# A three-branch decoder trunk on eight cores: the outputs of the S5 branch computed by 32-row products over four positions, with their tables reordered in DRAM

## The chip, the cores and the metric

The kernel runs on the 8 cores of one Trainium2 chip. Each core computes one prompt sequence (2048 positions) and 16 of the 128 sample rows, 2064 columns together. The cores exchange nothing. The time is the device time of the slowest core in microseconds.

## The reference

A trunk of two layers. What matters of a layer:

```python
h = rmsnorm(x, g1) * (1 + sc1) + sh1
pu, pv, ps, pga, pgb = split(h @ w_in)            # 1024 -> 5 x 1024
v = rmsnorm(gelu(pv), g_v)
y_a = gelu(pu) * (tril(W_s) mixed over 128 positions of v + b)
# S5: 64 channel groups of 16, each with 64 complex diagonal states
h_t = a_bar * h_{t-1} + b_bar @ ps_t ;  y_t = Re(C h_t) + D * ps_t
z = gelu(y);  y_b = z * sigmoid(z @ w_glu + b_glu)
x = x + gt1 * ((sigmoid(pga) * y_a + sigmoid(pgb) * y_b) @ w_out)
h = rmsnorm(x, g2) * (1 + sc2) + sh2
x = x + gt2 * (relu(h @ w_ff1) ** 2 @ w_ff2)      # 1024 -> 4096 -> 1024
```

## The kernel before

Features lie on the 128 partitions (8 tiles of 128, index k or m), positions along the free dimension: 2048 prompt columns in order of (block b, position i in 8, chunk c), and 16 sample columns. Every projection is a loop over column tiles of 416 or 400 (`TT`) and feature tiles, eight matmuls to a unit (`project`, L346 and L347). PE takes the eight PSUM banks in turn (`Banks.take`), and waits for the engine that empties the one it wants.

The program of each engine is written out by hand, in order. The stages of a layer on PE are S (the input of S5), `states` (L474, 32-row products of the S5 input tables), V, U with the mixing products, GA, GB, the S5 output (`s5_out`), GLU, OUT, the norm and the feed-forward part. Weight loads are issued by POOL in the order of `SEQ`, three slots deep; each load waits until the last reader of its slot is through (`freed`). Each set of 1024 x 512 weights is two DMAs with a cast.

**The scan.** Over the 256 stretches of eight positions the states are advanced by VectorE (DVE) as a generator, `scan`: first 31 steps of local sums, then a short pass over eight blocks, then 31 steps that leave the states 1 to 31. A step has three parts (one to a `yield`); `advance(chain, n)` runs n of them between other work. Before U it has run 66 parts, in each half of U 16, in GA 40, then the rest, stopped for the diagonals of the first two kernel tables. ScalarE (ACT) copies each state into `Hst` as bf16 (`state_copy`), interleaved with the GA and GB evacuations.

**The S5 output.** For each feature tile k, `kernel_of` makes eight lag matrices of 16 x 16 per group from the table of k (`tc`, loaded into a weight slot). `kernel_evac` on ACT copies lags 1 to 7 in four pieces, and `kernel_diag` on DVE writes lag 0 with D in four pieces, both into the block-diagonal 128 x 128 matrices `KTx`, which POOL has set to zero. `within` then forms, for pairs b of positions, the causal products of the eight positions (L565: 20 products of 128 x 128 a tile, 512 or 256 columns), and L587 adds what the states bring (64 products 128 x 32, four column groups side by side). ACT's GELU writes the result back into `bA` at its place (L1150). L598 and L604 do the same for the 16 sample columns, L1155 is their GELU. Six of the (k, b) banks are filled before the last state is there. GLU waits for the last GELU of the stage.

**SP's queue.** SP issues, per layer and in this order: the mixing matrices, h0 (L1800), gv16 (L1802, once the sample states are multiplied), the store of the sample states ss_o (L1804), the store gv_o, the store of the last states, and the loads of x for the residual. In layer 1 the first are preceded by the stores of x and the 4 MB load of the input tables (`gwtab`). The tables `tctab` are computed on chip and stored to DRAM by ACT's queue (and two by SP) ahead of layer 0's `states`, those of layer 1 during the feed-forward part of layer 0.

**V and the store.** V's values are written into `vtm`, which from the ninth position block on lies over `h0f` and `Ssm`, the source of ss_o. In `v_stage` ACT waits, at block 8 of the first half, for `ss_st`, the landing of that store.

## Time and profile before

| | |
|---|---|
| median of 3 runs (lowest, highest) | 2055.17 us (2052.17, 2178.89) |
| the profiled execution's own time | 2054.78 us |
| its span, slowest of the 8 cores (lowest) | 2053.2 us (2039.0) |
| PE busy | 1926.4 us, 94% |
| DVE, ACT, POOL busy | 60%, 45%, 8% |
| chain that ended last, share of PE | 75% |
| L346, 128x416 matmuls, mean of one | 342 ns |
| DMA ss_o, issue to landing | 3.4 us |
| weight DMA w_in, 512 KB, issue to landing | 10.1 us |
| tctab load, 640 KB, issue to landing | 4.2 us |

Busy times of PE count matmuls whose ends are modelled, so a duration of one matmul is more than the distance between two that follow one another. In the rows below a merged line gives the start of the first instruction, the time from there to the end of the last, and how many there are. In the lists of DMA queues the share is that of 16 engines over the window.

### The profile page before, as it was taken

Reading aid. Unit: us, or ns where it says so; the run is one execution under the profiler, and the core shown is the slowest. Engines: PE = TensorE matmul, PEld = TensorE weight load, DVE = VectorE, ACT = ScalarE, POOL = GpSimd, SP = SyncE. Lnnn points to the kernel's source line nnn. Section 1 sums busy time; section 2 is a strip of 40 time slices with the busy share of each in tenths; the row PEclk is TensorE's granted clock in tenths of the full one; section 3 lists DMA queues with packets and bytes.
Section 4 is the critical chain, followed back from the end, with each engine's and each line's share of the span. In section 5 each row is a group of like instructions: output and inputs, shape, how many; then the busy total and the mean of one; then the engine's idle time right before and its main releaser. Section 6 shows DMA issues by size and latency. Waiting matters only on the chain.

```text
span 2053.2 us, 38289 instructions; the slowest of 8 cores (2039.0 to 2053.2 us)
## 1 busy us (share of the span) xinstructions
PE 1926.4 (94%) x13577; PEld 1063.7 (52%) x13608; DVE 1233.3 (60%) x2671; ACT 922.7 (45%) x1871; POOL 156.0 (8%) x203
## 2 busy tenths in 40 slices
PE   1687999999999999999999899998999999999997
PEld 0244445554555555555555544554555555555554
DVE  6877888962664475576462588885366324343457
ACT  3865743454466334334066584445437530302113
POOL 1001101001000111011000100100000000000000
PEclk9889999999999999999999999999999999999998
DMA  9734544317541566776446321201753142222114
GB/s 182 165 102 95 66 60 57 63 56 145 91 112 27 84 107 120 124 134 112 74 144 163 55 43 22 42 26 59 153 123 82 21 63 42 42 41 37 27 21 166
DMA packets 156459, 171.87 MB, mean 84 GB/s; under 512 B 7728, under 2 KB 151216, under 8 KB 156144
## 3 DMA queue, kind: packets, MB, share of 16 engines
q0 software_dynamic: 91728, 99.40, 31.9%
q1 hardware_dynamic: 33184, 51.76, 7.9%
q10 hardware_dynamic: 31360, 18.26, 3.4%
q8 instruction: 113, 1.85, 0.4%
q14 instruction: 74, 0.61, 0.1%
HBM read 225.32 MB, written 32.96 MB: 126 GB/s over the span
## 4 chain that ended last, share of the span: by engine, by line
PE 75%; DVE 13%; issue 6%; ACT 3%; DMA 3%; DVEq 0%; POOL 0%; ACTq 0%; POOLq 0%; SPq 0%
PE ps L346 55%; PE ps L347 8%; DVE sb_arena L1267 8%; PE ps L494 3%; PE ps L565 3%; PE ps L587 2%; PE ps L474 2%; DVE sb_bB L1267 1%; DMA sb_wts<-w_ada 1%; PE ps L368 1%; DMA sb_wts<-w_in 1%; PE ps L357 1%; ACT sb_hb L1004 1%; DVE sb_bB L1502 1%; ACT sb_arena L669 0%
## 5 line engine op out<-in xcount | busy, mean ns | idle before, releaser
L346 PE MATMUL ps<-sb_hb,sb_wts 128*128 128x416 bf16 (+2 forms) x4461 | 902.0, 342 | 30.2 <-DVE sb_bA L1360 13.8
L346 PEld LDWEIGHTS ps<-sb_hb,sb_wts 128*128 128x128 bf16 x4480 | 432.2, 99 | 382.0 <-issue 50.3
L1334 DVE SCALAR_TENSOR_TENSOR sb_x<-ps,sb_mod,sb_x 128x416 f32<-128x416 f32 (+1 forms) x400 | 248.2, 642 | 161.4 <-PE ps L347 160.6
L346 PE MATMUL ps<-sb_bA,sb_wts 128*128 128x416 bf16 (+1 forms) x1680 | 332.3, 338 | 1.3 <-ACT sb_bA L1155 1.3
L346 PE MATMUL ps<-sb_bB,sb_wts 128*128 128x416 bf16 (+1 forms) x1680 | 332.3, 338 | 0.9 <-DVE sb_x L1334 0.9
L1039 ACT ACTIVATE sb_tb<-ps 128x416 bf16<-128x416 f32 (+1 forms) x320 | 157.1, 514 | 340.4 <-PE ps L347 320.7
L346 PEld LDWEIGHTS ps<-sb_bB,sb_wts 128*128 128x128 bf16 x1680 | 164.2, 98 | 129.6 <-issue 1.2
L346 PEld LDWEIGHTS ps<-sb_bA,sb_wts 128*128 128x128 bf16 x1680 | 163.8, 98 | 129.1 <-issue 1.5
L347 PE MATMUL ps<-sb_hb,sb_wts 128*128 128x416 bf16 (+3 forms) x640 | 218.1, 341 | 0.1
L1004 ACT ACTIVATE sb_hb<-sb_x 128x416 bf16<-128x416 f32 (+1 forms) x200 | 95.5, 535 | 173.4 <-DVE sb_x L1334 153.1
L1267 DVE TENSOR_TENSOR sb_arena<-sb_arena,sb_s5c 128x1024 f32<-128x1024 f32 (+2 forms) x152 | 150.3, 997 | 14.7 <-DVE sb_arena L1267 0.5
L1267 DVE TENSOR_TENSOR sb_bB<-sb_tb 128x416 bf16<-128x416 bf16 (+1 forms) x160 | 58.6, 373 | 139.2 <-ACT sb_tb L1039 138.9
L1267 DVE TENSOR_TENSOR sb_bA<-sb_tb 128x416 bf16<-128x416 bf16 (+1 forms) x160 | 59.0, 373 | 129.8 <-ACT sb_tb L1039 128.9
L1267 DVE TENSOR_TENSOR sb_aux<-sb_x,sb_aux 128x416 f32<-128x416 f32 (+1 forms) x160 | 89.4, 587 | 60.8 <-ACT sb_hb L1026 34.5
L494 PE MATMUL ps<-sb_wts,sb_hb 128*128 128x512 bf16 x500 | 113.4, 387 | 1.7 <-ACT sb_x L1053 0.6
L669 ACT ACTIVATE sb_aux<-sb_arena,sb_msk 128x256 bf16<-128x256 f32 x144 | 61.4, 496 | 100.3 <-DVE sb_arena L820 84.2
L1026 ACT ACTIVATE sb_hb<-sb_aux,sb_mod 128x416 bf16<-128x416 f32 (+1 forms) x160 | 101.3, 714 | 10.9 <-DVE sb_aux L1267 10.3
L1267 DVE TENSOR_TENSOR sb_arena<-sb_arena 128x448 f32<-128x448 f32 (+3 forms) x160 | 89.1, 563 | 16.2 <-DVE sb_arena L1267 0.9
L1267 DVE TENSOR_TENSOR sb_arena<-sb_x,sb_arena 128x512 f32<-128x512 bf16 x124 | 85.8, 692 | 12.9
L347 PEld LDWEIGHTS ps<-sb_hb,sb_wts 128*128 128x128 bf16 x640 | 63.1, 99 | 51.9 <-issue 2.3
L1267 DVE TENSOR_TENSOR sb_bB<-sb_bB,sb_tb 128x416 bf16<-128x416 bf16 (+2 forms) x240 | 87.7, 366 | 1.1 <-ACT sb_tb L1112 1.0
L1118 ACT ACTIVATE sb_x<-sb_arena 128x512 bf16<-128x512 f32 x64 | 42.5, 664 | 101.2 <-DVE sb_arena L1267 100.9
(158 smaller groups left out, 1740.8 us busy)
## 6 DMA issues: line engine op xcount, KB each, us to landing
sb_wts<-w_ff POOLq DMA_DIRECT2D x64, 512.0 KB, 8.5
sb_wts<-w_ada POOLq DMA_DIRECT2D x48, 512.0 KB, 10.2
sb_wts<-w_in POOLq DMA_DIRECT2D x40, 512.0 KB, 10.1
sb_x<-xT SPq DMA_DIRECT2D x8, 1664.0 KB, 18.8
sb_wts<-tctab POOLq DMA_DIRECT2D x16, 640.0 KB, 4.2
xs<-sb_x SPq DMA_DIRECT2D x4, 1664.0 KB, 6.2
sb_x<-xs SPq DMA_DIRECT2D x4, 1664.0 KB, 18.9
yT<-sb_x SPq DMA_DIRECT2D x4, 1664.0 KB, 6.2
```

The costliest lines, as they stand in the source:

```text
L346: h.matmul(bank[:, 0:tn], lhsT=wts[:, s, k, 128 * mm:128 * mm + 128], rhs=bufk(src, k, t0, tn), start=(k == 0), stop=False)
L347: h.matmul(bank[:, 0:tn], lhsT=wts[:, s, 7, 128 * mm:128 * mm + 128], rhs=bufk(src, 7, t0, tn), start=False, stop=True).then_inc(mm_done.s ...
L474: ins = h.matmul(bq[q][:, 256 * ri:256 * ri + 256].rearrange("p (b c) -> p b c", b=16), lhsT=GW[p, k, 7 - j, ri, :], rhs=place(k, j, 1)[p, ...
L494: ins = h.matmul(bank[:], lhsT=hb[:, k * NT + i * 128:k * NT + i * 128 + 128], rhs=wts[:, s, k, :], start=(k == 0), stop=(k == 7))
L565: h.matmul(bank[:, 256 * (lo - 2 * b):512].rearrange("p (i b c) -> p i b c", i=n, b=16), lhsT=KTx[:, k % 4, tau, :], rhs=place(k, lo - tau ...
L669: return h.activation(out=out, in_=in_, func=AF.Identity, scale=msk[:, col:col + 1])
L1004: done(h.activation(out=bufk(hb, k, t0, tn), in_=xt(ti)[:, k, :], func=AF.Square), ("sq", N, ti, k))
L1026: done(h.activation(out=bufk(hb, k, t0, hc), in_=tmp[(8 * j + k) % 3][:, 0:hc], func=AF.Identity, scale=mod[:, sc + k, 0:1], bias=mod[:, s ...
L1039: done(h.activation(out=slot[:, 0:tn], in_=pst_of[name, l, m, ti][:, 0:tn], func=AF.Relu), (name, l, m, ti))
L1118: done(h.activation(out=Hst[:, :, :, :, i, :].rearrange("p g r a w -> p (g r a) w"), in_=now.rearrange("p (n w) -> p n w", w=2), func=AF.C ...
L1267: done(h.tensor_tensor(out=out, in0=in0, in1=in1, op=op), key)
L1334: done(h.scalar_tensor_tensor(out=x[:, m, 0:hc], in0=p[:, 0:hc], scalar=mod[:, gate + m, 0:1], in1=x[:, m, 0:hc], op0=ALU.mult, op1=ALU.ad ...
```

## The change

- **Products.** `within` now works on 32 rows (one strip q of 32 channels) by 128 columns: for each strip, the 128 output rows of a bank are four positions of the strip's 32 channels (B is the half of the eight positions). Each tile k has 48 such products of 256 columns, four strips in turn, and takes four banks at once. The states add 16 full 128 x 128 products. `KTs` holds one 128 x 352 table a tile, lags along the columns, three zero lags first, so one copy of ACT and one diagonal of DVE make it.
- **Back to channels.** The GELU writes `z_by_pos`, which is by position. From there 16 copies of 32 partitions x 512 a tile bring it into `bA`: ACT makes two (`strip_to(k, 0 or 1, 0)`), DVE the other 14 (`to_channels`). Five tiles of `z_by_pos` lie in `hb`, which is free after GB.
- **Tables.** The output products need a table with the lags of one (strip, real or imaginary) side by side. SP copies `tctab` to a second DRAM tensor with eight DMAs (runs of 32 bf16 at the source, of 288 at the destination) and one plain copy, right after h0 in each layer, once the tables are stored. POOL's table loads read that tensor and wait for all nine.
- **GLU.** Its first half's weights are loaded into `hb` behind table 3 and leave the weight sequence. Its first column tile runs feature by feature over four banks, each waiting for the strips of that feature.
- **Scan.** One part runs while ACT takes V's root, one before U, four between U's halves, and within U the parts follow all units but the 16-column ones. `state_copy` runs six units earlier in GA and GB, and the copies of states 30 and 31 are no longer after GB.
- POOL sets only the zero lags of `KTs` to zero, and the identity is 32 wide.

```diff
-        seq += [("GLU", l, 0), ("ada", l, 10), ("GLU", l, 1), ("OUT", l, 0), ("OUT", l, 1)]
+        seq += [("ada", l, 10), ("GLU", l, 1), ("OUT", l, 0), ("OUT", l, 1)]
...
+    tr_d = dscratch("tcperm", [DEPTH, 8, 128, 2560], BF16)
...
-    KTx = aux_b.rearrange("p (s t m) -> p s t m", s=4, t=8)
+    KTs = aux_b[:, 0:1408].rearrange("p (s c) -> p s c", s=4)
...
+    z_by_pos = hb[:, 1024:11264].rearrange("p (s q n) -> p s q n", s=5, q=4)
+    wglu0 = hb[:, 12288:16384].rearrange("p (k n) -> p k n", k=8)
...
+    def strip_to(k, q, i):
+        return place(k, 0, 8)[32 * q:32 * q + 32, i::4, :, :]
+
+    def strip_from(k, q, i):
+        return z_by_pos[32 * i:32 * i + 32, k % 5, q, :].rearrange("p (i b c) -> p i b c", i=2, b=16)
...
-            return (t[:, 0:2304].rearrange("p (t q r m) -> p t q r m", t=9, q=4, r=2),
+            return (t[:, 0:2304].rearrange("p (q r t m) -> p t q r m", t=9, q=4, r=2),
...
-        def within(l, k, b):
-
-            bank = banks.take(e, act_done, ("z", l, k, b))
+        def within(l, k):
+
+            zb = [banks.take(e, act_done, ("z", l, k, q)) for q in range(4)]
             e.wait_ge(act_done, act_done.at(("kt", l, k)))
             e.wait_ge(dve_done, dve_done.at(("ktd", l, k)))
-            for tau in range(2 * b + 2):
-                lo = max(tau, 2 * b)
-                n = 2 * b + 2 - lo
-                h.matmul(bank[:, 256 * (lo - 2 * b):512].rearrange("p (i b c) -> p i b c", i=n, b=16), lhsT=KTx[:, k % 4, tau, :],
-                         rhs=place(k, lo - tau, n), start=(tau == 0), stop=(tau == 0), skip_group_check=(tau > 0))
-            return bank
+            for B in range(2):
+                for j in range(4 * B + 4):
+                    lag = 32 * (3 + 4 * B - j)
+                    for q in range(4):
+                        p = slice(32 * q, 32 * q + 32)
+                        first = B == 0 and j == 0
+                        h.matmul(zb[q][:, 256 * B:256 * B + 256].rearrange("p (b c) -> p b c", b=16), lhsT=KTs[p, k % 4, lag:lag + 128],
+                                 rhs=place(k, j, 1)[p, 0, :, :], start=first, stop=first, skip_group_check=not first, tile_position=(32 * q, 0))
+            return zb
...
         def s5_out(l, s0):
             s = s0
-
-
-            s_next = kernel_of(l, 1)
-            yb = {(0, b): within(l, 0, b) for b in (3, 2, 1, 0)}
-            for b in (3, 2):
-                yb[1, b] = within(l, 1, b)
             for k in range(8):
                 W, _ = tc_view(s)
-                for b in (3, 2, 1, 0):
-                    if (k, b) not in yb:
-                        yb[k, b] = within(l, k, b)
-                    e.wait_ge(act_done, act_done.at(("state", l, 31)))
-                    for i2 in range(2):
+                Wc = wts[:, s, :, :].rearrange("p k n -> p (k n)")[:, 0:2304].rearrange("p (c n) -> p c n", c=8)
+                zb = within(l, k)
+                if k < 7:
+                    s_next = kernel_of(l, k + 1)
+                e.wait_ge(act_done, act_done.at(("state", l, 31)))
+                for q in range(4):
+                    for B in range(2):
                         for ri in range(2):
-                            for q in range(4):
-                                p = slice(32 * q, 32 * q + 32)
-                                ins = h.matmul(yb[k, b][p, 256 * i2:256 * i2 + 256], lhsT=W[:, 2 * b + i2 + 1, q, ri, :],
-                                               rhs=Hst[:, 4 * k + q, ri, :, :, :].rearrange("p a i w -> p a w i"),
-                                               start=False, stop=False, skip_group_check=True, tile_position=(0, 32 * q))
-                    ins.then_inc(mm_done.sem, mm_done.one(("y", l, k, b)))
-
-                    if b == 3 and 0 < k < 7:
-                        s_next = kernel_of(l, k + 1)
+                            ins = h.matmul(zb[q][:, 256 * B:256 * B + 256], lhsT=Wc[:, 2 * q + ri, 32 * (4 * B + 1):32 * (4 * B + 5)],
+                                           rhs=Hst[:, 4 * k + q, ri, :, :, :].rearrange("p a i w -> p a w i"),
+                                           start=False, stop=False, skip_group_check=True)
+                    ins.then_inc(mm_done.sem, mm_done.one(("y", l, k, q)))
...
-            s = weights(("GLU", l, half))
+            s = weights(("GLU", l, 1)) if half else None
+            if half == 0:
+                e.wait_ge(glu_ld, glu_ld.at(l))
             for ti in UP:
                 t0, tn = TT[ti]
+                if half == 0 and ti == 0:
+                    bs = [banks.take(e, act_done, ("GLU", l, m, 0)) for m in range(4)]
+                    for k in range(8):
+                        e.wait_ge(dve_done, dve_done.at(("zc", l, k)))
+                        e.wait_ge(act_done, act_done.at(("zc", l, k)))
+                        for m in range(4):
+                            ins = h.matmul(bs[m][:, 0:tn], lhsT=wglu0[:, k, 128 * m:128 * m + 128], rhs=bufk(bA, k, t0, tn),
+                                           start=(k == 0), stop=(k == 7))
+                            if k == 7:
+                                ins.then_inc(mm_done.sem, mm_done.one(("GLU", l, m, 0)))
...
-                if n >= 9 and n % 3 == 0:
-                    state_copy(l, n // 3 - 3)
+                if n >= 3 and n % 3 == 0:
+                    state_copy(l, n // 3 - 1)
...
-                if n % 2 and n + 20 * half < 39:
-                    state_copy(l, 11 + 10 * half + n // 2)
+                if n % 2 and (half == 0 or n > 1):
+                    state_copy(l, 13 + 9 * half + n // 2)
...
-            e.wait_ge(pool_done, pool_done.at(("zero", l)))
-            for q in range(4):
-                p = slice(32 * q, 32 * q + 32)
-                done(h.activation(out=KTx[p, k % 4, 1:8, 32 * q:32 * q + 32], in_=kt_bank[l, k][p, 32:256].rearrange("p (t m) -> p t m", t=7),
-                                  func=AF.Copy), ("kt", l, k))
+            if k > 3:
+                e.wait_ge(mm_done, mm_done.at(("y", l, k - 4, 4)))
+            else:
+                e.wait_ge(mm_done, mm_done.at(("mix", l, 7, 4)))
+            done(h.activation(out=KTs[:, k % 4, 128:352], in_=kt_bank[l, k][:, 32:256], func=AF.Copy), ("kt", l, k))
...
+                    kernel_evac(l, k + 1)
+                for q in range(4):
+                    e.wait_ge(mm_done, mm_done.at(("y", l, k, q)))
+                    if k > 4:
+                        e.wait_ge(dve_done, dve_done.at(("zc", l, k - 5)))
+                    if q > 1:
+                        own(("z", l, k, q - 2))
+                        done(h.activation(out=strip_to(k, q - 2, 0), in_=strip_from(k, q - 2, 0), func=AF.Copy), ("zc", l, k))
+                    done(h.activation(out=z_by_pos[:, k % 5, q, :], in_=pst_of["z", l, k, q][:, :], func=AF.Gelu_apprx_tanh), ("z", l, k, q))
...
-                if n % 5:
+                if ti < 4:
...
+            done(h.scalar_tensor_tensor(out=KTs[:, k % 4, 96:128], in0=ident32[:], scalar=vec_sb[:, l, 64 + k:65 + k],
+                                        in1=kt_bank[l, k][:, 0:32], op0=ALU.mult, op1=ALU.add), ("ktd", l, k))
+
+        def to_channels(l, k):
             for q in range(4):
-                p = slice(32 * q, 32 * q + 32)
-                done(h.scalar_tensor_tensor(out=KTx[p, k % 4, 0, 32 * q:32 * q + 32], in0=ident[p, 32 * q:32 * q + 32],
-                                            scalar=vec_sb[p, l, 64 + k:65 + k], in1=kt_bank[l, k][p, 0:32], op0=ALU.mult, op1=ALU.add),
-                     ("ktd", l, k))
+                for i in range(1 if q < 2 else 0, 4):
+                    e.wait_ge(act_done, act_done.at(("z", l, k, q)))
+                    done(h.tensor_copy(out=strip_to(k, q, i), in_=strip_from(k, q, i)), ("zc", l, k))
...
-            v_finish(l)
+            v_finish(l, chain)
+            advance(chain, 1)
             u_half(l, 0, chain)
             mod_due()
+            advance(chain, 4)
...
-            advance(chain, 24)
-            kernel_diag(l, 1)
             advance(chain, 1000)
-            for k in range(2, 8):
-                kernel_diag(l, k)
+            for k in range(8):
+                if k < 7:
+                    kernel_diag(l, k + 1)
+                to_channels(l, k)
...
-                for i in range(2):
-                    e.wait_ge(tab_st[i], tab_st[i].at(("tc", l)))
-                e.wait_ge(late_st, late_st.at("x"))
-                h.dma_start(out=wts[:, s, :, :].rearrange("p k n -> p (k n)")[:, 0:2560], in_=tc_d[l, b]).then_inc(w_ld[s].sem, w_ld[s].dma(key))
+                e.wait_ge(perm_st, perm_st.at(l))
+                h.dma_start(out=wts[:, s, :, :].rearrange("p k n -> p (k n)")[:, 0:2560], in_=tr_d[l, b]).then_inc(w_ld[s].sem, w_ld[s].dma(key))
...
-                h.memset(aux_b, 0.0).then_inc(pool_done.sem, pool_done.one(("zero", l)))
+                h.memset(KTs[:, :, 0:96], 0.0).then_inc(pool_done.sem, pool_done.one(("zero", l)))
...
+            if key == ("tc", l, 3):
+                w = wsrc(("GLU", l, 0)).rearrange("(k p) n -> p k n", p=128)
+                for j in range(2):
+                    h.dma_start(out=wglu0[:, 4 * j:4 * j + 4, :], in_=w[:, 4 * j:4 * j + 4, :]).then_inc(glu_ld.sem, glu_ld.dma(l))
...
             h.dma_start(out=h0f, in_=h0_d[l]).then_inc(h0_ld.sem, h0_ld.dma(l))
+            for i in range(2):
+                e.wait_ge(tab_st[i], tab_st[i].at(("tc", l)))
+            e.wait_ge(late_st, late_st.at("x"))
+            for c in range(8):
+                h.dma_start(out=tr_d[l, :, :, 288 * c:288 * c + 288].rearrange("k p n -> (k p) n"),
+                            in_=tc_d[l, :, :, 0:2304].rearrange("k p (t c m) -> c (k p) t m", c=8, t=9)[c]).then_inc(perm_st.sem, perm_st.dma(l))
+            h.dma_start(out=tr_d[l, :, :, 2304:2560], in_=tc_d[l, :, :, 2304:2560]).then_inc(perm_st.sem, perm_st.dma(l))
             e.wait_ge(mm_done, mm_done.at(("ssm", l, 3)))
             h.dma_start(out=gv16, in_=gvb[l]).then_inc(gv_ld.sem, gv_ld.dma(l))
...
```

## Rows read from the trace of the kernel before

**Rows 1.** Timeline (start us, us, engine line op xcount [idle before]): edges of the two output stages.

```profile
436.80 4.06 PE L565 MATMUL ps<-sb_bA,sb_aux 128*128 128x512 bf16 x20
...
496.40 1.39 PE L346 MATMUL ps<-sb_bA,sb_wts 128*128 128x416 bf16 x7 [0.66 <-ACT sb_bA L1155]
...
1401.79 4.06 PE L565 MATMUL ps<-sb_bA,sb_aux 128*128 128x512 bf16 x20
...
1465.03 1.39 PE L346 MATMUL ps<-sb_bA,sb_wts 128*128 128x416 bf16 x7 [0.66 <-ACT sb_bA L1155]
```

**Rows 2.** Timeline of PE: one turn of the steady part of the stage.

```profile
460.44 1.79 PE L565 MATMUL ps<-sb_bA,sb_aux 128*128 128x512 bf16 x8
462.16 0.64 PE L587 MATMUL ps<-sb_x,sb_wts 128*32 128x256 bf16 x16
...
467.53 1.79 PE L565 MATMUL ps<-sb_bA,sb_aux 128*128 128x512 bf16 x8
```

**Rows 3.** Stretch of layer 0's output stage: busy us of each engine, clock, DMA share, GB/s.

```profile
core 2: us, PE busy (x) PEld busy (x) DVE busy (x) ACT busy (x) POOL busy (x), PEclk, DMA share, GB/s
436.40:496.40 60.00, 56.08 (x801) 27.54 (x801) 12.23 (x39) 32.43 (x75) 6.76 (x12) 1.00 0.42 100
```

**Rows 4.** Timeline: products of 32 rows in the stage `states` of layer 1.

```profile
1135.42 9.57 PE L474 MATMUL ps<-sb_bA,sb_bB 32*128 32x256 bf16 x335
```

**Rows 5.** ACT: four GELUs in the timeline, and the table evacuations as a group.

```profile
447.83 2.06 ACT L1150 ACTIVATE sb_bA<-ps 128x512 bf16<-128x512 f32 x4
...
L1143 ACT ACTIVATE sb_aux<-ps 32x224 bf16<-32x224 f32 x64 | 22.0, 344 | 1.2
```

**Rows 6.** DVE's one-source instructions by line: duration ns min/median/max, first and last start.

```profile
L1411 DVE CAST sb_arena<-sb_x x2: 420/422/423, 187.5 to 1160.9; 128x512 f32<-128x512 bf16 x2
...
L1439 DVE COPY sb_arena<-sb_arena x12: 224/226/3023, 323.1 to 1305.6; 128x64 f32<-128x64 f32 x12
```

**Rows 7.** Timeline of DVE: two scan steps' first parts, and the stop for a diagonal.

```profile
432.59 1.23 DVE L1267 TENSOR_TENSOR sb_arena<-sb_arena,sb_s5c 128x1024 f32<-128x1024 f32 x1
...
435.51 1.23 DVE L1267 TENSOR_TENSOR sb_arena<-sb_arena,sb_s5c 128x1024 f32<-128x1024 f32 x1
...
440.88 1.07 DVE L1546 SCALAR_TENSOR_TENSOR sb_aux<-sb_ident,sb_vec_sb,ps 32x32 bf16<-32x32 f32 x4 [2.55 <-ACT sb_aux L1143]
```

**Rows 8.** SP's queue in the timeline, and h0's landing in 1099 to 1135 us.

```profile
186.20 0.36 SPq L1804 DMA_DIRECT2D ss_o<-sb_x  x1
...
1099.45 0.35 SPq L1800 DMA_DIRECT2D sb_x<-h  x1
...
sb_x<-h SPq DMA_DIRECT2D x1, 512.0 KB, 12.1
```

**Rows 9.** Timeline of ACT: V's GELU of block 15, first half, both layers.

```profile
214.50 0.60 ACT L1075 ACTIVATE sb_x<-ps 128x512 bf16<-128x512 f32 x1 [0.52 <-PE ps L494]
...
1187.47 0.60 ACT L1075 ACTIVATE sb_x<-ps 128x512 bf16<-128x512 f32 x1 [0.52 <-PE ps L494]
```

**Rows 10.** DMA queues in 2.6:2.8 (core 0), 3:4, 150:160, 1140:1160 us: packets, MB, share.

```profile
q1 hardware_dynamic: 237, 0.02, 89.0%
...
q1 hardware_dynamic: 598, 0.06, 63.5%
...
q10 hardware_dynamic: 2080, 1.05, 36.7%
...
q0 software_dynamic: 2087, 2.07, 72.1%
```

**Rows 11.** Last tables stored (line's span; landing in 157 to 164 us); first table's reader.

```profile
L718 ACTq DMA_DIRECT2D tctab<-sb_arena x8: 366/366/385, 108.8 to 160.2; - x8
...
tctab<-sb_arena ACTq DMA_DIRECT2D x1, 512.0 KB, 5.9
...
408.11 0.40 PE L551 MATMUL ps<-sb_wts 128*32 128x256 bf16 x8
```

**Rows 12.** Timeline: a POOL memset and the DVE copy beside it.

```profile
322.46 3.54 POOL L1741 MEMSET sb_aux<- 128x4096 bf16 x1
...
323.07 3.02 DVE L1439 COPY sb_arena<-sb_arena 128x64 f32<-128x64 f32 x1
```

More of the change, by code:

```diff
@@ L262, in build_once @@
     late_st = sig("late_st")
+    perm_st = sig("perm_st")
+    glu_ld = sig("glu_ld")
     gw_ld = sig("gw_ld")
@@ L344, in project @@
         def project(bank, s, mm, src, t0, tn, key):
+            w = wglu0 if s is None else wts[:, s, :, :]
             for k in range(7):
-                h.matmul(bank[:, 0:tn], lhsT=wts[:, s, k, 128 * mm:128 * mm + 128], rhs=bufk(src, k, t0, tn), start=(k == 0), stop=False)
-            h.matmul(bank[:, 0:tn], lhsT=wts[:, s, 7, 128 * mm:128 * mm + 128], rhs=bufk(src, 7, t0, tn), start=False, stop=True).then_inc(
+                h.matmul(bank[:, 0:tn], lhsT=w[:, k, 128 * mm:128 * mm + 128], rhs=bufk(src, k, t0, tn), start=(k == 0), stop=False)
+            h.matmul(bank[:, 0:tn], lhsT=w[:, 7, 128 * mm:128 * mm + 128], rhs=bufk(src, 7, t0, tn), start=False, stop=True).then_inc(
                 mm_done.sem, mm_done.one(key))
@@ L597, in s5_out @@
                     e.wait_ge(dve_done, dve_done.at(("ktd", l, k + 1)))
-                h.matmul(ys[:, 256:272], lhsT=KTx[:, k % 4, 0, :], rhs=bA[:, k * NT + 2048:k * NT + 2064], start=(k == 7), stop=(k == 7),
-                         skip_group_check=(k < 7))
                 e.wait_ge(h0b_ld, h0b_ld.at(l))
+                for q in range(4):
+                    p = slice(32 * q, 32 * q + 32)
+                    h.matmul(ys[p, 256:272], lhsT=KTs[p, k % 4, 96:128], rhs=bA[p, k * NT + 2048:k * NT + 2064], start=(k == 7), stop=(k == 7),
+                             skip_group_check=(k < 7), tile_position=(32 * q, 32 * q))
                 for ri in range(2):
@@ L1139, in kernel_evac @@
             e.wait_ge(mm_done, mm_done.at(("kt", l, k)))
-            e.wait_ge(pool_done, pool_done.at(("zero", l)))
-            for q in range(4):
-                p = slice(32 * q, 32 * q + 32)
-                done(h.activation(out=KTx[p, k % 4, 1:8, 32 * q:32 * q + 32], in_=kt_bank[l, k][p, 32:256].rearrange("p (t m) -> p t m", t=7),
-                                  func=AF.Copy), ("kt", l, k))
+            if k > 3:
[3 more added lines that the diff above has]
+            done(h.activation(out=KTs[:, k % 4, 128:352], in_=kt_bank[l, k][:, 32:256], func=AF.Copy), ("kt", l, k))
         def s5_out(l):
             for k in range(8):
-                for b in (3, 2, 1, 0):
-                    e.wait_ge(mm_done, mm_done.at(("y", l, k, b)))
-                    done(h.activation(out=place(k, 2 * b, 2), in_=pst_of["z", l, k, b][:].rearrange("p (i b c) -> p i b c", i=2, b=16),
-                                      func=AF.Gelu_apprx_tanh), ("z", l, k, b))
-                    if b == 3 and 0 < k < 7:
-                        kernel_evac(l, k + 1)
+                if k < 7:
+                    kernel_evac(l, k + 1)
+                for q in range(4):
+                    e.wait_ge(mm_done, mm_done.at(("y", l, k, q)))
[5 more added lines that the diff above has]
+                    done(h.activation(out=z_by_pos[:, k % 5, q, :], in_=pst_of["z", l, k, q][:, :], func=AF.Gelu_apprx_tanh), ("z", l, k, q))
                 e.wait_ge(mm_done, mm_done.at(("y", l, k, 4)))
@@ L1478, in mask_matrices, with v_finish @@
             tt(wsm[:], wsm[:], tmask[:].unsqueeze(1).to_broadcast([128, 4, 128]), ALU.mult, ("wsm", l))
-        def v_finish(l):
+        def v_finish(l, chain):
             e.wait_ge(act_done, act_done.at(("vq", l, 1, 16)))
@@ L1488, in v_finish @@
             for hh in range(4):
[L1489 removed]
+                done(h.tensor_scalar(out=WI[:, hh, :], in0=ident32[0:16, 0:16], scalar1=vec_sb[0:16, l, 92 + hh:93 + hh], scalar2=vrs[0:16, 16:17],
                                      op0=ALU.mult, op1=ALU.mult), ("WI", l))
@@ L1552, in glu_stage @@
             n0 = n_tb[0]
+            own(("zc", l, 7))
+            e.wait_ge(act_done, act_done.at(("zc", l, 7)))
+            e.wait_ge(act_done, act_done.at(("zs", l, 7)))
             for n in range(42):
@@ L1645, in _ @@
             mod_due()
-            v_finish(l)
+            v_finish(l, chain)
+            advance(chain, 1)
             u_half(l, 0, chain)
             mod_due()
+            advance(chain, 4)
             u_half(l, 1, chain)
```

19 lines of the change are left out of this document (9 added, 10 removed).

## The prediction

> **What bounds the kernel now.** I read the page first: TensorE (PE) is busy 94% of the span and holds 75% of the chain that ended last (the table of the page). Work taken off PE is therefore worth its time, if what feeds PE keeps up. The chain names two lines of the S5 output, L565 and L587, so I read its two stages in the timeline. From the first kernel product to the first GLU product they last from 436.8 to 496.4 and from 1401.8 to 1465.0 us [rows 1]. One turn k of the steady part starts at 460.44, the next at 467.53, 7.09 us apart [rows 2], and PE is 56.1 of 60 us busy while DVE is busy 12.2 and ACT 32.4 [rows 3]. DVE and ACT have room to give, PE has none.
>
> Then I read what the change leans on elsewhere: the SP queue, which gets nine new DMAs per layer, and what stands behind them there.
>
> **PE in a turn.** Before, the kernel part streams 36 blocks of 256 columns and the state part 64 products that run four side by side, 16 blocks: 52 blocks. Seven 416-column matmuls take 1.39 us, of which the last one's own 0.34 [rows 1], so 0.175 each; a block is 0.108 us, 5.6 in all. The other 1.49 of 7.09 us are the table product, the sample products and nine changes of tile shape. After: 48 products of 32 rows, and 16 full ones. Products of 32 rows by 256 columns, four row groups round robin, exist: 335 of them in 9.57 us, 28.6 ns each [rows 4]. So 48 x 28.6 ns = 1.37, 16 x 0.108 = 1.72, and of the 1.49, as five of nine changes stay, 0.83. PE's turn is 3.9 us; with all 1.49 it would be 4.6.
>
> **ACT in a turn.** Four GELUs of 128x512 take 2.06 us [rows 5]. The four 32x224 evacuations at 344 ns [rows 5] become one of 128x224; I take 0.35. Two strip copies are new; 32x512 costs a lane as much as a GELU does, 0.51 each. With the sample GELU about 3.6 us: under PE.
>
> **DVE in a turn.** New are 14 copies of 32x512 bf16 from partition strip i to strip q, and one diagonal instead of four. No such copy is in the trace. From below: a 128x64 copy, 0.226 us; from above: a cast of 512 elements, bf16 to f32, 0.422 [rows 6]. I take 0.30: nearer the first, for the cast writes twice the bytes. Between two instructions that change the strip 31 ns pass (four diagonals of 244 ns in 1.07, [rows 7]), so 14 x 0.33 + 0.3 = 4.9 us. DVE is the new bound of a turn; its ends are 3.9 (level with PE) and 6.6.
>
> **Start and end of the stage.** The scan step of 2.92 us (432.59 to 435.51, [rows 7]) is what PE waits for at the start: a diagonal at 440.88 after 2.55 idle, 1.07 long, then one step, puts state 31 at 444.9. Six parts of steps, two whole steps, move into V's end and U, 5.8 us, and the stop for the second diagonal goes, 3.6: 435.5, before PE is through with GB. In U they take DVE time that waits now; I cost them at nothing, and if that cover were gone they'd cost their own 5.8 us. What is late next is PE's first turn: products 1.4, table 0.4, states 0.4, a table load of ACT 1.3 and the GELU, some 4.2 us from 436.8. Then eight turns of DVE, 39.2, then the last row of GLU products, 0.7: 480.9. GLU's first four units now run feature by feature, so they're done by then; before they were done at 496.4 + 32 x 0.175 = 502.0. Gain in layer 0: 21.1. Layer 1: 1401.8 + 4.2 + 39.9 = 1445.9 against 1470.6: 24.7. **Together 46 us.** With a DVE turn of 6.6 it is 19, with 3.9 it is 62. GLU's first weights load behind table 3 and have some 20 us to land in hb, dead after GB; the smaller POOL memset frees 3 us of DVE in GA, costed at nothing.
>
> **The reorder, and the queue it stands in.** Each layer, SP issues eight DMAs from DRAM to DRAM whose source runs are 32 bf16 = 64 bytes: 8 x 1024 x 9 = 73,728 runs, 4,608 for each of 16 engines, and one plain copy. Behind them on SP stand the load gv16 and the store ss_o. ACT waits for ss_o before V's ninth unit, as V's values overwrite its source. PE then fills the eight banks that units 1 to 8 gave back, and stops after unit 16: at 214.5 in layer 0 and 1187.5 in layer 1 [rows 9]. Now ss_o is issued at 186.20 [rows 8] and is nowhere near.
> The price of a 64-byte run is what no row shows. From below: at full share, 237 packets of 68 bytes (cT) in 0.2 us, 12.0 ns each (0.890 x 3.2 us / 237). From above: the 512-byte stores of tables, 28.2 ns (0.367 x 160 / 2080). The same 68-byte load over a whole us, with another queue in between, 17.0 ns (0.635 x 16 / 598) [rows 10]. I take 17.0, as the reorder too shares the engines: 78.3 us; ends 55 and 130. A gain isn't possible, it is added traffic.
> The Trainium skill (DMA: Bandwidth & Descriptors, Specifications) says that transfers below 512 bytes go through a read-modify-write. The rows, 68 bytes cheaper than 512, don't show it for a load; if it held for stores of 64 bytes into DRAM, the sum would go by the upper end.
> Layer 0: the tables are stored at 160.2 + 5.9 = 166.1 [rows 11]; 78.3; four weight DMAs share the engines, 14.4 (0.721 x 20, [rows 10]); ss_o's own 3.4: it lands at 262.2, **47.7** after 214.5. Layer 1: h0 is issued at 1099.45 and lands 12.1 later behind the 4 MB of gwtab, which shows that the queue keeps its order [rows 8]; 1111.6 + 78.3 + 14.4 + 3.4 = 1207.7, **20.2** after 1187.5. Nothing later makes this up, PE being the bound behind V: 68 us. At 12.0 ns 25 and 0; at 28.2 ns 99 and 72. The first reordered table is wanted at 408.1 [rows 11], which even the upper end meets.
>
> **Sum.** Against the profiled execution's own 2054.8 us (the median of the runs shown, 2055.2, is 0.4 more): 2054.8 - 46 + 68 = 2077 us. About 2%, 41 us, is what a measurement of this kernel tells from no change.
>
> **The rivals.**
> *Slower: the reorder is much longer.* One mechanism, the store ss_o behind it, in V. Each ns per run costs 4.6 us in each layer, 9.2 together, so from 19 ns the kernel is slower by over 2% (2096). At 28.2 ns: 2054.8 - 46 + 171 = 2180. For it: two sides in DRAM, short runs, eight cores at once, and a queue that must make 73,728 descriptors. Against: the 12 and 17 ns. Chance 0.35.
> *Faster: V doesn't wait.* The short runs are read ahead and cost under 8 ns, or the reorder ends before V's stop: 2054.8 - 46 = 2009. Against it stands that no packet in these rows is under 12 ns. Chance 0.14.
> *DVE's copies meet POOL.* A copy that began at 323.07 beside a POOL memset of 322.46 to 326.0 took 3.02 us instead of 0.226 and ended with it [rows 6, 12]. POOL issues weight and table DMAs 6.8 us long in the stage [rows 3], 8.3 with GLU's; if each holds a copy up, 17 us for both layers: 2094, and more if POOL's loads wait in turn. The Trainium skill (SBUF — State Buffer, Who interferes with whom) makes the pair of ports that the two engines share an exclusive lock; the trace agrees for a memset, and no row has a copy beside a DMA issue. Chance 0.08.
> *The change doesn't do what it says:* the four row groups don't overlap with K = 32 read from KTs. The row of 28.6 ns speaks against it; it would be 4 us more a turn, so 2120. Chance 0.03.
> The forecast itself, 12 to 19 ns: 0.40, own range 2034 to 2096.
>
> **Range and chances.** 2012 to 2155: below, the case without a wait; above, 25.5 ns per run. Under 2014 some 0.15, over 2096 some 0.39, the rest 0.46.
>
> **What would show it.** A turn of S5 of 4.9 us with DVE full, PE and ACT not; a strip copy of 0.30. PE's stop in V from 214 to about 262 in layer 0, and ACT's ninth V GELU waiting for the DMA ss_o. SP's queue: nine issues, gv16 and ss_o long after them. State 31 copied before GB ends. I am wrong if V runs through, if the reorder goes on into U (then the slower case), or if turns last over 6 us.

## The result, and the profile after

The changed kernel's profiled execution took 2087.25 us, and its undisturbed executions stand to those of the kernel before as 1.0173 (95% interval 1.0157 to 1.019): 35 us slower, within the 2% band. The median over all five of its executions is 2241.63 us, because three of them ran with one die at a lower clock; such executions are left out of the ratio and of all times that follow. (The kernel before had five executions too, with a median of 2055.17 us.) The forecast was 2077.

PE was the bound before and still is, but it is busy 31 us less and the span is 32 us longer. The page of the profile after, busy us and share of each engine, and the chain that ended last:

```profile
span 2085.6 us, 38078 instructions; the slowest of 8 cores (2073.6 to 2085.6 us)
PE 1895.4 (91%) x13336; PEld 1063.5 (51%) x13336; DVE 1284.2 (62%) x2847; ACT 928.3 (45%) x1855; POOL 150.5 (7%) x203
...
PE 70%; SPq 9%; DVE 7%; DMA 6%; ACT 4%; issue 3%; ACTq 0%; DVEq 0%; POOL 0%; POOLq 0%
```

"SPq 9%" is new: a queue stands in the chain. I followed it through V. SP's queue in the timeline (start, us, line, what, how many), both layers:

```profile
161.89 76.79 SPq L1839 DMA_DIRECT2D tcperm<-tctab  x8
238.72 8.55 SPq L1841 DMA_DIRECT2D tcperm<-tctab  x1
...
248.21 0.37 SPq L1845 DMA_DIRECT2D ss_o<-sb_x  x1
...
1130.64 85.27 SPq L1839 DMA_DIRECT2D tcperm<-tctab  x8
...
1225.37 0.37 SPq L1845 DMA_DIRECT2D ss_o<-sb_x  x1
```

ss_o was issued at 186.20 before [rows 8] and is now issued at 248.21. ACT's ninth GELU of V, in the timeline of ACT, and PE's last V product and what it waited for, in that of PE:

```profile
253.64 0.60 ACT L1097 ACTIVATE sb_x<-ps 128x512 bf16<-128x512 f32 x1 [48.65 <-DMA ss_o<-sb_x]
...
1230.77 0.60 ACT L1097 ACTIVATE sb_x<-ps 128x512 bf16<-128x512 f32 x1 [19.36 <-DMA ss_o<-sb_x]
```

```profile
199.64 17.86 PE L506 MATMUL ps<-sb_wts,sb_hb 128*128 128x512 bf16 x82
254.38 1.03 PE L511 MATMUL ps<-sb_wts,sb_hb 128*16 128x128 bf16 x32 [36.88 <-ACT sb_x L1097]
...
1231.51 1.03 PE L511 MATMUL ps<-sb_wts,sb_hb 128*16 128x128 bf16 x32 [7.59 <-ACT sb_x L1097]
```

Two things are to be seen: ACT's wait is longer than PE's, as PE has eight banks to fill before it stops, and only PE's 44.5 us (36.88 + 7.59) cost time.

Where the rest went comes from the first starts of each stage on PE in the two timelines (lengths in us; V without the stop; S5 to the end of GLU's first four units):

| stage | before | after | difference |
|---|---|---|---|
| states, layers 0 and 1 | 25.1, 22.7 | 31.1, 29.0 | +12.3 |
| V without the stop | 60.0, 58.2 | 62.4, 61.3 | +5.5 |
| the stop in V | 0, 0 | 36.9, 7.6 | +44.5 |
| U, GA, GB | 191.8, 185.4 | 194.2, 189.8 | +6.8 |
| S5 | 65.2, 68.8 | 50.5, 50.5 | -33.0 |

The sum is +36. The states of layer 0 begin 3.0 us earlier than before, which I have not explained, and what lies between and behind these stages differs by less than 1 us; the spans differ by 32.4. The start of that stage in PE's timeline, before and after:

```profile
159.88 5.60 PE L474 MATMUL ps<-sb_bA,sb_bB 32*128 32x256 bf16 x192 [2.76 <-DVE sb_bA L1360]
...
156.91 10.76 PE L486 MATMUL ps<-sb_bA,sb_bB 32*128 32x256 bf16 x316 [3.19 <-DVE sb_bA L1383]
```

The expectations of runs 1 to 3 put states at +9.3 in place of +12.3: they took the start of layer 0's stage from a timeline row that its window had cut off. And the table compares the slowest core of each run, core 2 before and core 0 after. The medians of the eight cores are 25.5 and 18.2 us before, 31.2 and 28.9 after, so by the medians states costs 16 us more, and not 12. The S5 stage of layer 0 in PE's timeline, from its first turn to GLU's first units [rows 1, 2 before]:

```profile
481.55 1.49 PE L580 MATMUL ps<-sb_bA,sb_aux 32*128 32x256 bf16 x48
...
487.62 0.19 PE L607 MATMUL ps<-sb_bA,sb_aux 32*32 32x16 bf16 x4 [2.32 <-DMA sb_hb<-h]
...
503.35 0.62 PE L563 MATMUL ps<-sb_wts 128*32 128x256 bf16 x8 [3.24 <-DMA sb_wts<-tcperm]
503.90 3.59 PE L596 MATMUL ps<-sb_x,sb_wts 128*128 128x256 bf16 x16
...
516.65 1.49 PE L580 MATMUL ps<-sb_bA,sb_aux 32*128 32x256 bf16 x48
...
518.40 1.99 PE L596 MATMUL ps<-sb_x,sb_wts 128*128 128x256 bf16 x16
521.32 0.19 PE L607 MATMUL ps<-sb_bA,sb_aux 32*32 32x16 bf16 x4 [0.93 <-DVE sb_aux L1568]
...
521.59 1.49 PE L580 MATMUL ps<-sb_bA,sb_aux 32*128 32x256 bf16 x48
...
531.17 0.86 PE L629 MATMUL ps<-sb_bA,sb_hb 128*128 128x416 bf16 x4 [0.88 <-DVE sb_bA L1575]
```

The last turn that DVE limits is 516.65 to 521.59, 4.94 us; 48 products of 32 rows take 1.49. But one turn, with the wait of 3.24 for a table and the 16 products that take 3.59 us instead of 1.99 behind it, is 10.35 (497.37 to 507.72). Layer 1 has the same turn with a wait of 5.99. DVE's side, the group of strip copies, and its timeline beside those two turns:

```profile
L1575 DVE COPY sb_bA<-sb_hb 32x512 bf16<-32x512 bf16 x224 | 66.6, 297 | 14.7 <-ACT sb_hb L1179 7.8
...
511.55 4.40 DVE L1575 COPY sb_bA<-sb_hb 32x512 bf16<-32x512 bf16 x14 [0.54 <-ACT sb_hb L1179]
515.99 0.25 DVE L1568 SCALAR_TENSOR_TENSOR sb_aux<-sb_ident,sb_vec_sb,ps 128x32 bf16<-128x32 f32 x1
516.26 4.63 DVE L1575 COPY sb_bA<-sb_hb 32x512 bf16<-32x512 bf16 x14
```

### The profile page after: what moved, and what is told of

Its sections match the earlier page's. It is cut to its first block, busy times and chain, and to the rows that moved or that the text cites. A ratio compares the mean times of both kernels' runs of the same rounds, so it can differ in the third digit from the quotient of the medians.

```text
span 2085.6 us, 38078 instructions; the slowest of 8 cores (2073.6 to 2085.6 us)
## 1 busy us (share of the span) xinstructions
PE 1895.4 (91%) x13336; PEld 1063.5 (51%) x13336; DVE 1284.2 (62%) x2847; ACT 928.3 (45%) x1855; POOL 150.5 (7%) x203
## 3 DMA queue, kind: packets, MB, share of 16 engines
q8 instruction: 111, 1.82, 0.4%
## 4 chain that ended last, share of the span: by engine, by line
PE 70%; SPq 9%; DVE 7%; DMA 6%; ACT 4%; issue 3%; ACTq 0%; DVEq 0%; POOL 0%; POOLq 0%
PE ps L358 55%; PE ps L359 8%; SPq L1839 8%; PE ps L506 3%; DMA sb_wts<-w_in 1%; DMA sb_wts<-w_ada 1%; DMA sb_wts<-tcperm 1%; PE ps L380 1%; DVE sb_bB L1526 1%; DVE sb_arena L842 1%; DVE sb_bA L1575 1%; SPq L1841 1%; DVE sb_arena L1290 1%; PE ps L596 1%; PE ps L369 1%
## 5 line engine op out<-in xcount | busy, mean ns | idle before, releaser
L358 PE MATMUL ps<-sb_hb,sb_wts 128*128 128x416 bf16 (+3 forms) x4480 | 902.4, 342 | 35.8 <-DVE sb_bA L1383 14.9
L358 PE MATMUL ps<-sb_bA,sb_wts 128*128 128x416 bf16 (+1 forms) x1400 | 276.9, 338 | 0.0
L359 PE MATMUL ps<-sb_hb,sb_wts 128*128 128x416 bf16 (+3 forms) x640 | 218.1, 341 | 0.0
L358 PEld LDWEIGHTS ps<-sb_bA,sb_wts 128*128 128x128 bf16 x1400 | 136.5, 98 | 106.5
L506 PE MATMUL ps<-sb_wts,sb_hb 128*128 128x512 bf16 x512 | 118.6, 396 | 0.6 <-ACT sb_x L1075 0.4
L506 PEld LDWEIGHTS ps<-sb_wts,sb_hb 128*128 128x128 bf16 x512 | 51.6, 101 | 66.2 <-issue 10.9
```

The source lines that it names most:

```text
L358: h.matmul(bank[:, 0:tn], lhsT=w[:, k, 128 * mm:128 * mm + 128], rhs=bufk(src, k, t0, tn), start=(k == 0), stop=False)
L359: h.matmul(bank[:, 0:tn], lhsT=w[:, 7, 128 * mm:128 * mm + 128], rhs=bufk(src, 7, t0, tn), start=False, stop=True).then_inc(mm_done.sem, m ...
L506: ins = h.matmul(bank[:], lhsT=hb[:, k * NT + i * 128:k * NT + i * 128 + 128], rhs=wts[:, s, k, :], start=(k == 0), stop=(k == 7))
```

## The experiments

Theory: three parts of the change cost what S5 wins: the queue order, the reorder's traffic beside states, and GLU's load ahead of the tables. Rivals stand in each expectation. The lines of a diff are shortened where a comment stands. Each time is a median of 3 to 5 executions, with the interval of the ratio to the kernel before on the same chip (medians of 2053 to 2055 us).

**1. The nine issues behind ss_o.**

```diff
-            for c in range(8): h.dma_start(out=tr_d[l, ...)   # and the ninth
             e.wait_ge(mm_done, mm_done.at(("ssm", l, 3)))
             h.dma_start(out=gv16, in_=gvb[l])
             e.wait_ge(dve_done, dve_done.at(("ssm", l, 3)))
             h.dma_start(out=ss_o[l], in_=Ssm)
+            for c in range(8): h.dma_start(out=tr_d[l, ...)   # and the ninth
```

> The nine issues that reorder the tables stand on SP behind those of gv16 and ss_o, nothing else differs from the changed kernel. Theory of the queue order: the small runs cost time only because ss_o stands behind them, so V's stop (36.9 + 7.6 = 44.5 us) goes, and the gaps of states with them, as the traffic starts only when states is over (-9.3): 2087.3 - 44.5 - 9.3 = 2033.5 us. Rival, the traffic itself: the same gaps and slower clock go with the small runs into V and U, where they now lie: 2087.3 - 44.5 = 2043 us or more, with more issue gaps of PE in V and U than the changed kernel has. Third: the reorder now ends too late or holds up V's and U's weights: over 2050.

2045.13 us, 0.994 (0.9918 to 0.9962): 42 us less than the changed kernel, some 10 us below the kernel before, which is clear of the noise but within the 2% band, and nearer the second forecast. Neither forecast had what the waits of the slowest core show in U (engine line waited for: total us, times, longest):

```profile
PE ps L523 <- DVE sb_bB L1526: 12.1, 1, 12.1
...
DVE sb_bB L1526 <- DMA gv_o<-sb_bB: 18.7, 1, 18.7
```

The store gv_o stands behind the nine issues now and is issued at 300.59 (in run 6 below at 254.52), and DVE must not overwrite its source in U's fifth block. The same error was made once more, one place down the queue. On all eight cores DVE waits for gv_o. On cores 1 and 7, with spans of 2016 us, the store is issued at 278.60 and 277.10, DVE waits 9.2 and 8.3 us, and only 1.0 and 1.7 us of it reach PE.

**2. The same bytes in whole rows.**

```diff
-                h.dma_start(out=tr_d[l, :, :, 288 * c:288 * c + 288].rearrange("k p n -> (k p) n"),
-                            in_=tc_d[l, :, :, 0:2304].rearrange("k p (t c m) -> c (k p) t m", c=8, t=9)[c])
+                h.dma_start(out=tr_d[l, c, :, 0:2304], in_=tc_d[l, c, :, 0:2304])
```

> The nine issues stay where they are and carry the same bytes, but as whole rows of 4,608 bytes, so the tables stay in the old order and the outputs of S5 are computed from wrongly ordered tables (left out: the reordering). Theory of the run size: the nine take some 26 us in place of 85, ss_o lands before V's ninth GELU, the stop goes and states has its old length: 2087.3 - 44.5 - 9.3 = 2033 us. Rival, the bytes: states stays 9 us longer and V's clock low, 2043. A third: if the nine still end after 215, part of the stop stays, over 2050.

2045.74 us, 0.9951 (0.9934 to 0.9969). V has no stop, so the number of runs, and not the bytes, was its cause. But only 42 of the 54 us came back, as the rival has it, and more strongly: states of layer 0 grew. PE's timeline there:

```profile
166.10 5.23 PE L486 MATMUL ps<-sb_bA,sb_bB 32*128 32x256 bf16 x124 [2.00 <-DVE sb_x L1392]
177.90 6.60 PE L486 MATMUL ps<-sb_bA,sb_bB 32*128 32x256 bf16 x124 [6.57 <-issue]
189.63 4.06 PE L486 MATMUL ps<-sb_bA,sb_bB 32*128 32x256 bf16 x72 [5.13 <-issue]
...
201.91 0.26 PE L496 MATMUL ps<-sb_bA,sb_bB 32*128 32x16 bf16 x12 [7.74 <-issue]
```

From 158.5 to 202.2 it takes 43.7 us, against 25.1 before: three stops of 5 to 8 us in which PE waited for nothing that the profile shows ("issue"). Such gaps sum to 19.4 us here, to 7.0 in the kernel before and to 10.2 in the changed one, so they don't need the small runs. In layer 1, where the whole copy was issued by 1119, before states began at 1137, states takes 25.7. All eight cores have the long stage in layer 0, from 33.3 to 45.3 us (23.1 to 27.4 before).

**3. The reorder alone, in the kernel before.**

```diff
             h.dma_start(out=h0f, in_=h0_d[l])
+            for c in range(8): h.dma_start(out=tr_d[l, ...)   # and the ninth
             e.wait_ge(mm_done, mm_done.at(("ssm", l, 3)))
```

> The kernel before with the nine issues alone added at the same place of SP's queue (S5 still reads the tables in the old order, and waits for the reorder). Theory that all of the loss outside S5 but the extra scan steps belongs to the reorder: V's stop 44.5, states 9.3, V at a lower clock 5.4: 2055 + 59 = 2114 us. Rival, states' gaps belong to something else of the change: 2055 + 44.5 = 2100. Rival, U to GB's 6.9 us belong to it too and not to the scan steps: 2121.

2116.66 us, 1.0296 (1.0281 to 1.0312), 61.2 us above the kernel before: the first forecast, 2114, within 3 us. The stop is 44.0 us in all, and the gaps named "issue" in states sum to 6.2 + 3.0 us in layer 0 and 11.9 in layer 1:

```profile
PE ps L501 <- ACT sb_x L1077: 44.0, 2, 36.7
...
PE ps L476 <- issue: 18.1, 7, 4.6
```

In the kernel before the same gaps are 7.0 and 5.1 us. The whole stage takes 29.5 and 31.5 us here, 13.2 more than before, and V without its stop 6.5 more, while U, GA and GB are not longer. So the reorder costs 61 us, and the rest of the change is worth the difference to the 35 us that were lost: 26 us, which agrees with the table (33.0 in S5 less 6.8 in U, GA and GB).

**4. As 1, GLU's first weights behind table 6.**

```diff
-            if key == ("tc", l, 3):
+            if key == ("tc", l, 6):
                 w = wsrc(("GLU", l, 0)).rearrange("(k p) n -> p k n", p=128)
```

> As the first, and GLU's first weights are loaded behind table 6 in place of table 3. Theory that these 1 MB hold up tables 3 to 5 in the S5 stage (waits of 3.2 us in layer 0 and 7.5 in layer 1, and the lower clock after each): 9 to 14 us below the first run of this call. Rival, the tables come late by their slots and not by the weights' load: within 2 us of the first. Second rival: the weights now come late for GLU, whose first matmul then waits for them: up to 5 us above the first.

2042.23 us, 0.9939 (0.9916 to 0.9962): no difference from 1 that is clear of the noise, as the first rival has it, but not for its reason. The trace shows why: behind table 6 is still ahead of table 7, and the wait went there. PE's timeline, layer 0:

```profile
487.55 1.38 PE L580 MATMUL ps<-sb_bA,sb_aux 32*128 32x256 bf16 x43
491.37 0.39 PE L580 MATMUL ps<-sb_bA,sb_aux 32*128 32x256 bf16 x5 [2.44 <-issue]
494.78 0.62 PE L563 MATMUL ps<-sb_wts 128*32 128x256 bf16 x8 [3.03 <-DMA sb_wts<-tcperm]
```

**5. The nine issues behind gv_o too.** The block of run 1 is moved one statement pair further:

```diff
             e.wait_ge(dve_done, dve_done.at(("vs32", l)))
             h.dma_start(out=gv_o[l], in_=vs32)
+            for c in range(8): h.dma_start(out=tr_d[l, ...)   # and the ninth
```

> The nine issues stand behind gv_o too, so behind all that U waits for. In the run with them behind ss_o alone the slowest core's PE stood 12.1 us in U's fifth block for DVE, and DVE 18.7 us for gv_o, which left SP's queue only at 300.6. Theory: that queue order is the whole of it, 2045.3 - 12.1 = 2033 us. Rival: the slowest core only changes (its spans reached 2042.5 on a core where I read no such wait yet), within 3 us of 2045. Third: the reorder, now from about 285 to 385, delays the weights of GA and GB or is late for table 0 (wanted at 402): 2045 or more.

2024.85 us, 0.986 (0.9844 to 0.9875). The wait for gv_o is gone from the slowest core, the cores are closer (2005 to 2023 us), and 20.3 us came back, 8 more than forecast. Of the two slowest cores, from V's last product to S5's first in layer 0 run 1 took 211.7 us and this one 194.4: 17.3 in place of 12.1. PE waited for ACT's slots in U, behind the stop, 6.5 + 3.3 us in run 1 and 4.1 + 1.7 here, which is 4 of the 5 us between; the last 3 are spread over the span and stay open. Small runs beside U, GA and GB do PE no harm: those 194.4 us were 193.9 in the kernel before and 196.1 in the changed one, which has none there. In layer 1 the medians of the eight cores for U, GA and GB are 188.5 us here and 189.5 in the changed kernel.

**6. As 5, GLU's first weights behind table 7.** As run 4's edit, with 7 in place of 6.

> As the run before it, and GLU's first weights are issued behind table 7, the last. With them ahead of table 7 the trace showed PE wait 3.0 us for table 7, an instruction gap of 2.4 us and 1.6 us of lower clock behind it in one layer. Theory of the load order: 5 to 8 us a layer come back, 2033 - 12 = 2021 us. Rival: table loads are late by their own slots (each is issued when the table three before it is done, and lands about 5 us later): within 3 us of the run before it. Second rival: GLU's first matmul now waits for the weights, up to 5 us a layer above.

2019.07 us, 0.9836 (0.9819 to 0.9854): 5.8 us less in all, where 12 were forecast. In the median of the eight cores the two S5 stages are shorter by 3.8 us each. The waits for tables fell from 4.8 and 3.0 us in the two stages to 0.3 and 0.6, and GLU's first units are done 47.1 and 44.6 us after the stage begins, against 50.5 and 50.5 in the changed kernel. But the turns between no longer catch up: DVE limits each of them. PE's timeline of layer 0:

```profile
460.91 1.49 PE L580 MATMUL ps<-sb_bA,sb_aux 32*128 32x256 bf16 x48
...
465.43 0.19 PE L607 MATMUL ps<-sb_bA,sb_aux 32*32 32x16 bf16 x4 [0.78 <-DVE sb_aux L1568]
465.70 1.63 PE L580 MATMUL ps<-sb_bA,sb_aux 32*128 32x256 bf16 x48
```

**7. As 6, scan steps and state copies in the order of before.**

```diff
-                if ti < 4:
+                if n % 5:
                     advance(chain, 1)
-            advance(chain, 1)                    # in v_finish, and once behind it
...
-            advance(chain, 4)                    # between U's halves
...
-                if n >= 3 and n % 3 == 0:
-                    state_copy(l, n // 3 - 1)    # in GA; GB's likewise
+                if n >= 9 and n % 3 == 0:
+                    state_copy(l, n // 3 - 3)
```

> As the run before it, with the scan steps in V's and U's waits, and the copies of the states on ACT, as in the kernel before (states 30 and 31 are then copied behind GB). Theory that the extra steps make U and GA wait (ACT's tb slots: PE waited 6.5 + 3.3 us for them in one layer of the first run, 1.4 + 2.9 in the kernel before): the U stage gives back 4 to 6 us a layer, but state 31 comes 4 to 5 us later at the start of S5, so the sum is within 4 us of the run before it. Rival: U's waits are of no account and state 31 is late for S5: 8 us above. Second rival: state 31 would not be late: 10 us below.

2012.78 us, 0.9801 (0.9784 to 0.9819): 6.3 us less than 6, between the theory and the second rival, and 41 us, 2%, below the kernel before. The extra steps were not covered. From V's first product to S5's first it takes 251.0 us in place of 254.2 in layer 0, and 245.8 in place of 249.0 in layer 1. This run puts back two things, the scan steps and the copies of the states, and the eight cores tell them apart: in U, where the steps were, the medians are 71.5 and 69.1 us in place of 74.0 and 73.1; in GA and GB, where the copies were moved, they are 119.9 and 116.9 in place of 119.5 and 116.9. So the cost was that of the steps. In exchange state 31 is late in layer 1 on the slowest core, and PE waits 3.5 us for it there:

```profile
PE ps L596 <- ACT sb_x L1140: 3.5, 1, 3.5
```

**8. As 6, with 8 of DVE's 14 copies.**

```diff
-                for i in range(1 if q < 2 else 0, 4):
+                for i in range(2, 4):
```

> As the second of this call, with 8 in place of DVE's 14 strip copies a turn (left out: the copies of strip 0, and of strip 1 for all positions, so that a part of S5's output never reaches its place). Theory that DVE's 14 copies (0.30 us each, 4.4 of a turn of 4.7 to 4.9) set the turn: it falls to PE's own 4.0 to 4.2, 16 turns by 0.6 give 10 us less. Rival: the landing of the tables (issued when table k-3 is done, wanted one turn and 1.5 us later, landing 5 us after issue) sets it: less than 4 us and PE's waits for tcperm grow. Second rival: ACT (3.6 us a turn) or the waits at the start and the end of the stage: between.

2012.67 us, 0.9799 (0.9781 to 0.9816): 6.4 us less than 6, between the theory (10) and the first rival (under 4). Both are true in turn. PE's timeline of layer 1:

```profile
1394.88 1.49 PE L580 MATMUL ps<-sb_bA,sb_aux 32*128 32x256 bf16 x48
...
1398.82 1.49 PE L580 MATMUL ps<-sb_bA,sb_aux 32*128 32x256 bf16 x48
...
1401.98 0.40 PE L563 MATMUL ps<-sb_wts 128*32 128x256 bf16 x8 [1.67 <-DMA sb_wts<-tcperm]
...
1404.50 1.49 PE L580 MATMUL ps<-sb_bA,sb_aux 32*128 32x256 bf16 x48
```

A turn falls to PE's own 3.94 us, and the tables, whose buffer is free only when the table three before is used up, then miss two turns of eight by 1.7 us. The next bound is 0.9 us away.

**9. As 7, one of the 14 copies on ACT.**

```diff
-                for i in range(1 if q < 2 else 0, 4):
+                for i in range(1 if q < 3 else 0, 4):
...
+                own(("z", l, k, 2))
+                done(h.activation(out=strip_to(k, 2, 0), in_=strip_from(k, 2, 0), func=AF.Copy), ("zc", l, k))
```

> As the third run of the last call (old scan steps, reorder behind gv_o, GLU's weights behind table 7), and one of DVE's 14 strip copies a turn (quarter 2, strip 0) is made by ACT, whose copy takes 0.62 us for DVE's 0.30. Theory that DVE's sum sets the turn (4.8 to 5.2 us with DVE nearly full, PE waiting 0.7 to 1.1 us a turn for DVE's diagonal): 0.30 us off 14 of the 16 turns, 2012.8 - 4.2 = 2008.6 us. Rival: with ACT at 4.2 us of a turn and its copy behind the last GELU of a quarter, the turn is handed to ACT: 2012.8 or up to 5 above.

2010.47 us (2008.28 to 2018.29), 0.9799 (0.9768 to 0.983). In time not to be told from run 7. The turn did fall; PE's timeline of layer 0:

```profile
446.73 1.49 PE L580 MATMUL ps<-sb_bA,sb_aux 32*128 32x256 bf16 x48
...
451.23 1.49 PE L580 MATMUL ps<-sb_bA,sb_aux 32*128 32x256 bf16 x48
...
470.87 7.47 PE L629 MATMUL ps<-sb_bA,sb_hb 128*128 128x416 bf16 x32 [1.89 <-ACT sb_bA L1178]
```

4.50 us, against 4.8 in runs 6 and 7. The forecast per turn holds there; its 4 us in all are less than this run's interval of 6 us to either side. PE waits for ACT in some turns now, and GLU waits 1.9 us for ACT's last copy (1.0 in run 7), as the rival has it: over the eight cores the two stages are 2.2 and 0.6 us shorter than in run 7. These times give no reason to prefer one of the two.

## Why the prediction was right or wrong

The time, 2087.25 for the profiled execution against 2077, is right within some 10 us, and the mechanism was the likeliest case: ss_o behind the reorder, V stopped. Its terms were less right than its sum.

- **PE in a turn, right.** Forecast 3.9 us, measured 3.94 where nothing else limits it (run 8); the 48 products take 1.49 (forecast 1.37).
- **DVE as the new bound, right.** Copy 297 ns against 0.30; a turn of 4.94 against 4.9. Runs 8 and 9 show that DVE sets it: six copies fewer give 3.94, one fewer 4.50. ACT's strip copy was mis-sized (0.62 us for 0.51), without effect.
- **State 31 before GB ends, right.** Its copy began at 480.76, GB ended at 481.5. But the cover for the steps moved into U did not exist: I costed them at nothing, with 5.8 us a layer as the price without cover. Run 7 gives 6.3 us back, and U alone is shorter there by 2.5 and 4.0 us. That step failed.
- **S5's gain, mis-sized: 46 forecast, 33.0 measured.** The term that failed is the one of "some 20 us to land" for GLU's weights. I asked whether they would be in time and not what they hold up. They are ahead of table 4 on the way in, and one turn a layer is 10.35 and 11.63 us in place of 4.9. Moved behind table 7 the waits go, and the stage of layer 1 takes 44.6 us (run 6) where the forecast had 44.1. In layer 0 it takes 47.1; there the first turn's wait for h0b, 2.37 us, was not in the sum at all.
- **The price of a run, right.** In 73 us (165 to 238) the queue moved 61,235 packets, 3,827 per engine, 19.1 ns each with the weight DMAs between them; 17.0 and the 14.4 us for four weight DMAs make 20.1. ss_o landed at 253.6 against 262.2. On the page's rule on transfers below 512 bytes (the Trainium skill, DMA: Bandwidth & Descriptors, Specifications) the sum would have gone by 28.2 ns; the measured 19.1 show no such extra here.
- **The stop, mis-sized: 68 forecast, 44.5 measured.** In layer 0, 47.7 became 36.9: ss_o landed 8.6 us earlier, and PE stopped 3.0 later (217.5 for 214.5). In layer 1, 20.2 became 7.6: ss_o landed 5.6 us earlier, counted from the issue of h0 on, and V stopped 7.6 later, since states had become longer.
- **What the sum lacked: 18 us around the stop.** The reorder makes states longer by 12.3 us and V by 5.5. I had counted its traffic only as a delay of ss_o. Run 3 shows it without the rest of the change: 61 us, 44 of them the stop.

So two errors, 13 us too much gain and some 25 us of cost left out (states, V, and U to GB), were in good part made up by a stop 23.5 us too long. That the sum came within 10 us is luck; that the store behind the reorder would stop V is not. Of the rivals, the much longer reorder did not occur. "V doesn't wait" came true in runs 5 to 7, by another order and not by a lower price: 2013 to 2025 us against the 2009 it gave.

The rival that DVE's copies meet POOL came true in its mechanism and not in its price. The 224 strip copies have a mean of 297 ns and a median of 285, but the longest took 593, beside a DMA issue of POOL that had begun before it:

```profile
L1575 DVE COPY sb_bA<-sb_hb x224: 280/285/593, 486.0 to 1501.4; 32x512 bf16<-32x512 bf16 x112
...
522.22 0.74 POOL L1743 DMA_DIRECT2D sb_wts<-w_glu  x1 [3.35 <-PE ps L612]
...
522.46 0.59 DVE L1575 COPY sb_bA<-sb_hb 32x512 bf16<-32x512 bf16 x1
```

On this core all 15 copies over 340 ns overlap such an issue, and no copy without one beside it took more than 291. That agrees with the exclusive lock on the shared ports that the Trainium skill (SBUF — State Buffer, Who interferes with whom) describes. Not every copy beside an issue is held up (75 overlap one), so it adds up to 2.8 us in both layers (224 times 12.3 ns), against the 17 that the rival priced. Nor did POOL's loads wait for the copies to an extent that shows: the tables land 4.6 us after their issue in run 6 and 5.0 in run 8, which has fewer copies.

## What to carry to other kernels

Ahead of a new long DMA on a queue, write down everything that stands behind it and who waits for each: here there were two victims, ss_o and gv_o, and the same issues put behind both turned 35 us lost into 29 won. A load that is early enough for its own reader can still be too early for the loads behind it. And work put into another engine's waits is free only if the trace shows that those waits aren't on the way to PE.
